# The vector-matrix product of the modulation in a two-block transformer: from VectorE's running sums to TensorE's broadcast weights

### What is the reference?

```python
D_MODEL, DEPTH, SEQ, D_FF = 1024, 2, 512, 4096

def first_block(x, mem, ...):
    for layer in range(DEPTH):
        ...                                   # three kinds of attention, then attention to mem
        h = rms_norm(x, ffn_norm_g[layer])
        x = x + jnp.square(jax.nn.relu(h @ w_ff1[layer])) @ w_ff2[layer]
    return x

def second_block(x, c, ada_w, ada_b, ...):
    cond = jax.nn.silu(c)                     # (1, 1024)
    for i in range(DEPTH):
        mod = (cond @ ada_w[i] + ada_b[i])[:, None, :]      # ada_w[i]: (1024, 6144)
        sh1, sc1, g1, sh2, sc2, g2 = jnp.split(mod, 6, axis=-1)
        h = rmsnorm(x, norm_mix[i]) * (1 + sc1) + sh1
        ...                                   # windowed or dilated attention
        x = x + g1 * y
        h = rmsnorm(x, norm_ffn[i]) * (1 + sc2) + sh2
        x = x + g2 * swiglu(h, ffn_w_in[i], ffn_w_out[i])
    return rmsnorm(x, final_norm)
```

### Which lines change?

The product moves to TensorE. The weights of a matmul are now one element of `silu(c)` per partition, broadcast to 32 columns, and what streams is the panel of `ada_w` itself, 256 float32 columns. Four panels go to four groups of 32 output rows of bank 7, and 8 matmuls each sum over all 1024 features. So a layer has 6 sets of 32 matmuls, after the steps 5, 10, ... 30. ScalarE copies the 128 x 256 result to SBUF, TensorE transposes it in two squares one step later, and VectorE adds one column of each group to `mods`. The loads are rearranged to four panels a set. Apart from that, `su_ri` is split into two semaphores in the setup; the work there is the same.

```diff
--- before.py
+++ after.py
@@ -80,9 +80,10 @@
 ST_END = ST_B + 2
 
 
-ADA_HALVES = 12
-ADA_LOADS = [[(0, 0)], [(0, 1)], [(1, 0)], [(1, 1)]] + [
-    [(h, g) for h in range(2, ADA_HALVES) for g in range(2) if 2 * h + 3 + g == x] for x in range(4, 31)]
+ADA_SETS = 6
+ADA_AT = (5, 10, 15, 20, 25, 30)
+ADA_LOADS = [[(0, 1)], [(0, 2)], [(0, 3)], [(0, 0)]] + [
+    [(n, g) for n in range(1, ADA_SETS) for g in range(4) if 5 * n + 3 + min(g, 2) == x] for x in range(4, 31)]
 Y_FEED = (1, 2, 3, 4, 21, 22, 23, 24)
 OUT_FEED = (7, 8, 9, 16, 17, 18, 19, 20)
 BANKS = 4
@@ -212,10 +213,10 @@
         self.split_hi = sem("split_hi")
         self.split_done = sem("split_done")
         self.panels_begun = sem("panels_begun")
-        self.ada_in = [sem("ada_in0"), sem("ada_in1")]
+        self.ada_in = sem("ada_in")
         self.ada_mm = sem("ada_mm")
         self.ada_row = sem("ada_row")
-        self.ada_sum = sem("ada_sum")
+        self.ada_tr = sem("ada_tr")
         self.ada_add = sem("ada_add")
         self.left_pe = sem("left_pe")
         self.left_act = sem("left_act")
@@ -244,6 +245,7 @@
         self.su_xc = sem("su_xc")
         self.su_act = sem("su_act")
         self.su_ri = sem("su_ri")
+        self.su_memn = sem("su_memn")
         self.su_rb = sem("su_rb")
         self.su_t5 = sem("su_t5")
         self.su_lam = sem("su_lam")
@@ -517,11 +519,11 @@
         pafin = PA[:, 96:104]
 
         ada_panel = lambda g: PROJ[:, 4 * g:4 * g + 4, :].rearrange("p a n -> p (a n)")
-        ada_row = RS[:, 0, :]
-
-        def ada_pair(h, k):
-
-            return PROJ[:, 8 * (h % 2):8 * (h % 2) + 8, :].rearrange("p a n -> p (a n)").rearrange("p (g x) -> p g x", g=2)[:, :, 256 * k:256 * k + 256]
+        ada_row = RS[:, 0, 0:256]
+
+        def ada_copies(c):
+
+            return [n for n, x in enumerate(ADA_AT) if min(x // 2 + 1, FF_CHUNKS - 1) == c]
 
         def da_steps(u):
 
@@ -739,14 +741,14 @@
 
                 def modulation(x):
 
-                    for h, g in ADA_LOADS[x]:
-                        if h >= 2:
-                            sp.wait_ge(s.ada_sum, KT * (L * ADA_HALVES + h - 1))
-                        else:
+                    for n, g in ADA_LOADS[x]:
+                        if n and g == 0:
+                            sp.wait_ge(s.ada_mm, L * ADA_SETS + n)
+                        if not n:
                             sp.wait_ge(s.g_tile, L * G_LAYER + G_MQ + 2)
-                        c0 = 512 * h + 256 * g
-                        sp.dma_start(ada_panel(2 * (h % 2) + g).rearrange("p (k c) -> p k c", k=KT),
-                                     t["ada_w_2"][L, :, c0:c0 + 256].rearrange("(k p) c -> p k c", p=P)).then_inc(s.ada_in[h % 2], 16)
+                        c0 = 1024 * n + 256 * g
+                        sp.dma_start(ada_panel(g).rearrange("p (k c) -> p k c", k=KT),
+                                     t["ada_w_2"][L, :, c0:c0 + 256].rearrange("(k p) c -> p k c", p=P)).then_inc(s.ada_in, 16)
 
                 panel(0, base + PN_FF, KT, 256, t["w_ff1"][L, :, 0:256])
                 for c in range(FF_CHUNKS - 1):
@@ -1057,7 +1059,7 @@
             pe.transpose(PS[:, 4, 0:112], PROJ[0:112, 14, 0:P], C[0:112, C_ID:C_ID + 112])
             pe.transpose(PS[:, 4, 112:208], PROJ[0:96, 14, P:2 * P], C[0:96, C_ID:C_ID + 96])
             pe.transpose(PS[:, 4, 208:232], PROJ[0:24, 14, 2 * P:3 * P], C[0:24, C_ID:C_ID + 24]).then_inc(s.su_rowc, 1)
-            pe.wait_ge(s.su_ri, 1 + MT)
+            pe.wait_ge(s.su_memn, MT)
             for f in range(KT):
                 pe.wait_ge(s.su_xc, KT + f - BANKS + 1)
                 for i in range(MT):
@@ -1618,12 +1620,24 @@
                             ins = mm(bank, WH[b][:, col:col + P], U[:, c % 2, k, 0, :], start=False, stop=k == 1)
                         ins.then_inc(s.f_tile, 1)
 
-                def ada(h):
-
-                    pe.wait_ge(s.ada_row, L * ADA_HALVES + h + 1)
-                    for j in range(4):
-                        ins = mm(PS[:, 7, j:j + 1], ada_row[:, P * j:P * j + P], ones[:, 0:1], start=True, stop=True)
+                def ada(n):
+
+                    at = L * ADA_SETS + n
+                    pe.wait_ge(s.ada_in, 64 * (at + 1))
+                    if at:
+                        pe.wait_ge(s.ada_add, at)
+                    for k in range(KT):
+                        for q in range(4):
+                            ins = mm(PS[32 * q:32 * q + 32, 7, 0:256], SM[:, SM_C + k:SM_C + k + 1].to_broadcast([P, 32]),
+                                     ada_panel(q)[:, 256 * k:256 * k + 256], start=k == 0, stop=k == KT - 1)
                     ins.then_inc(s.ada_mm, 1)
+
+                def ada_turn(n):
+                    at = L * ADA_SETS + n
+                    pe.wait_ge(s.ada_row, at + 1)
+                    for j in range(2):
+                        ins = pe.transpose(PS[:, 7, 256 + j * P:256 + j * P + P], ada_row[:, j * P:j * P + P], ident)
+                    ins.then_inc(s.ada_tr, 1)
 
                 begin(pb + PN_FF)
                 for k in range(KT):
@@ -1647,8 +1661,10 @@
                         down(c)
                     elif c < FF_CHUNKS - 1:
                         up(c + 1)
-                    if x % 2 == 0 and 0 <= c - 2 < ADA_HALVES:
-                        ada(c - 2)
+                    if x in ADA_AT:
+                        ada(ADA_AT.index(x))
+                    if x - 1 in ADA_AT:
+                        ada_turn(ADA_AT.index(x - 1))
                 pe.drain().then_inc(s.left_pe, 1)
 
 
@@ -2336,14 +2352,14 @@
                 act.wait_ge(s.nbc, nn + 2)
                 f(RS[:, 1, :], PS[:, 7, :], ACT.Copy).then_inc(raw.rs, 1)
                 for c in range(FF_CHUNKS):
-                    if 0 <= c - 3 < ADA_HALVES:
-                        act.wait_ge(s.ada_sum, KT * (L * ADA_HALVES + c - 2))
-                        f(ada_row, PS[:, 7, :], ACT.Copy).then_inc(s.ada_row, 1)
                     for j in range(2):
                         act.wait_ge(s.g_evac, gb + c * 2 + (G_FF + j + 5))
                         f(PS[:, 2 * (c % 2) + j, :], SQ[:, j, :], ACT.Square).then_inc(s.u_in, 1)
                         act.wait_ge(s.u_in, L * 32 + 2 * c + j + 1)
                         f(U[:, c % 2, j, 0, :], PS[:, 2 * (c % 2) + j, :], ACT.Copy).then_inc(s.uhi, 1)
+                    for n in ada_copies(c):
+                        act.wait_ge(s.ada_mm, L * ADA_SETS + n + 1)
+                        f(ada_row, PS[:, 7, 0:256], ACT.Copy).then_inc(s.ada_row, 1)
                 act.drain().then_inc(s.left_act, 1)
 
 
@@ -2586,7 +2602,7 @@
             v.wait_ge(s.su_ri, 1)
             for i in range(MT):
                 row = projf[:, 4096 + i * D:4096 + (i + 1) * D]
-                v.tensor_scalar(row, row, SM[:, SM_MS + i:SM_MS + i + 1], None, ALU.mult).then_inc(s.su_ri, 1)
+                v.tensor_scalar(row, row, SM[:, SM_MS + i:SM_MS + i + 1], None, ALU.mult).then_inc(s.su_memn, 1)
             for i in range(KT):
                 v.wait_ge(s.su_tr, KT + i + 1)
                 v.tensor_copy(MEMT[:, i, :], PS[:, i % BANKS, 0:N_MEM]).then_inc(s.su_xc, 1)
@@ -2811,32 +2827,17 @@
                         v.wait_ge(s.uhi, L * 32 + c * 2 + (j + 1))
                         v.tensor_tensor(U[:, e, j, 1, :], PS[:, 2 * e + j, :], U[:, e, j, 0, :].bitcast(F32), ALU.subtract).then_inc(s.ulo, 1)
 
-                def ada(h):
-
-                    acc = PS[:, 7, :].rearrange("p (g x) -> p g x", g=2)
-                    if L or h:
-                        v.wait_ge(s.ada_add, L * ADA_HALVES + h)
-                    v.wait_ge(s.ada_in[h % 2], 32 * (L * ADA_HALVES // 2 + h // 2 + 1))
-                    for k in range(KT):
-                        by = SM[:, SM_C + k:SM_C + k + 1]
-                        if k:
-                            v.wait_ge(s.ada_sum, KT * (L * ADA_HALVES + h) + k)
-                            v.scalar_tensor_tensor(acc, ada_pair(h, k), by, acc, ALU.mult, ALU.add).then_inc(s.ada_sum, 1)
-                        else:
-                            v.tensor_scalar(acc, ada_pair(h, k), by, None, ALU.mult).then_inc(s.ada_sum, 1)
-
                 lo(0, 0)
                 for c in range(FF_CHUNKS):
-                    if 0 <= c - 2 < ADA_HALVES:
-                        ada(c - 2)
                     if c < FF_CHUNKS - 1:
                         lo(c + 1, (c + 1) % 2)
                     for i in range(KT):
                         residual(i, BANKS + (c * 8 + i) % 3, s.f_tile, s.f_evac, L * F_LAYER + F_MIX + c * 8 + i)
-                    if 0 <= c - 2 < ADA_HALVES:
-                        m = mods[:, L, 4 * (c - 2):4 * (c - 2) + 4]
-                        v.wait_ge(s.ada_mm, L * ADA_HALVES + c - 1)
-                        v.tensor_tensor(m, m, PS[:, 7, 0:4], ALU.add).then_inc(s.ada_add, 1)
+                    for n in ada_copies(c):
+                        v.wait_ge(s.ada_tr, L * ADA_SETS + n + 1)
```

(3 more changed lines are left out.)

### What did one profiled run look like?

One profiled execution on the slowest core, in us unless ns is written; L12 is line 12 of the kernel. 1 busy time (PEld: TensorE's weight loads), 2 busy tenths in 40 slices (PEclk: granted clock), 3 DMA queues, 4 the chain that ended last, 5 costly groups with the idle time before them and its releaser, 6 DMA issues.

```text
span 2812.1 us, 35502 instructions
## 1 busy us (share of the span) xinstructions
PE 2648.6 (94%) x14709; PEld 2108.1 (75%) x14709; DVE 1142.8 (41%) x1991; ACT 684.9 (24%) x1345; POOL 1295.4 (46%) x520
## 2 busy tenths in 40 slices
PE   6998988999989989889999899899999899899998
PEld 4877656888878776668888766688888787688886
DVE  4244254566642442545666424422322234322223
ACT  3234343111112343431111134310000233200101
POOL 3543023555556430235555462365656431365662
PEclk8999898999999998999999999999999999999999
DMA  5321012455423210134554210223222221122221
GB/s 197 90 70 46 16 60 92 148 191 183 150 90 90 70 46 16 61 98 151 186 180 152 83 66 33 70 90 101 93 96 98 67 65 35 56 94 96 98 90 59
DMA packets 221949, 265.36 MB, mean 94 GB/s; under 512 B 19200, under 2 KB 196952, under 8 KB 221688
## 3 DMA queue, kind: packets, MB, share of 16 engines
q1 hardware_dynamic: 219432, 256.84, 28.6%
q10 hardware_dynamic: 2384, 6.62, 0.7%
HBM read 258.72 MB, written 4.72 MB: 94 GB/s over the span
## 4 chain that ended last, share of the span: by engine, by line
PE 91%; DVE 4%; ACT 3%; issue 1%; DMA 0%; POOL 0%; DVEq 0%; SPq 0%; ACTq 0%
PE PS L925 9%; PE PS L928 9%; PE PS L929 9%; PE PS L1614 4%; PE PS L893 4%; PE PS L897 4%; PE PS L898 4%; PE PS L1618 4%; PE PS L1617 4%; PE PS L1157 1%; PE PS L1255 1%; PE PS L1161 1%; PE PS L1160 1%; PE PS L909 1%; PE PS L1887 1%; PE PS L912 1%
## 5 line engine op out<-in xcount | busy, mean ns | idle before, releaser
L817 POOL TENSOR_SCALAR WH<-RAW 128x2048 fp32r<-128x2048 f32 x178 | 341.8, 1920 | 1267.7 <-issue 1014.8
L819 POOL TENSOR_TENSOR WL<-RAW,WH 128x2048 fp32r<-128x2048 f32 x178 | 821.4, 4615 | 14.8
L925 PE MATMUL PS<-Hh,WL 128*128 128x512 f32 x1152 | 448.6, 389 | 0.0
L928 PE MATMUL PS<-Hl,WH 128*128 128x512 f32 x1152 | 448.2, 389 | 0.0
L929 PE MATMUL PS<-Hh,WH 128*128 128x512 f32 x1152 | 448.2, 389 | 0.0
L2499 DVE SCALAR_TENSOR_TENSOR X<-PS,X 128x512 f32<-128x512 f32 x304 | 209.1, 689 | 231.4 <-PE PS L1618 137.4
L925 PEld LDWEIGHTS PS<-Hh,WL 128*128 128x128 f32 x1152 | 216.2, 188 | 45.4 <-issue 0.4
L929 PEld LDWEIGHTS PS<-Hh,WH 128*128 128x128 f32 x1152 | 216.2, 188 | 45.0
L928 PEld LDWEIGHTS PS<-Hl,WH 128*128 128x128 f32 x1152 | 216.2, 188 | 44.6
L2849 DVE TENSOR_TENSOR PS<-SQ,PS 128x512 f32<-128x512 f32 x44 | 30.6, 696 | 435.4 <-PE PS L929 435.4
L1614 PE MATMUL PS<-U,WL 128*128 128x512 f32 x512 | 202.0, 395 | 0.0
(11 more groups left out here) (484 smaller groups left out, 4821.4 us busy)
## 6 DMA issues: line engine op xcount, KB each, us to landing
RAW<-in_w_ff SPq DMA_DIRECT2D x64, 1024.0 KB, 5.5
PROJ<-in_ada_w SPq DMA_DIRECT2D x48, 1024.0 KB, 8.4
RAW<-in_ffn_w_in SPq DMA_DIRECT2D x44, 1024.0 KB, 5.1
RAW<-in_ffn_w_out SPq DMA_DIRECT2D x22, 1024.0 KB, 4.9
RAW<-in_w_in SPq DMA_DIRECT2D x20, 1024.0 KB, 5.4
RAW<-in_w_out SPq DMA_DIRECT2D x8, 1024.0 KB, 5.0
RAW<-in_a_w_in SPq DMA_DIRECT2D x6, 1024.0 KB, 4.9
RAW<-in_b_w_in SPq DMA_DIRECT2D x12, 512.0 KB, 4.6
```

The lines of the kernel that those rows point to most:

```text
L817: pool.tensor_scalar(WH[b][:, :], RAW[b][:, :], 1.0, 1.0, ALU.mult, ALU.mult).then_inc(s.split_hi, 1)
L819: pool.tensor_tensor(WL[b][:, :], RAW[b][:, :], WH[b][:, :].bitcast(F32), ALU.subtract).then_inc(s.split_done, 1)
L925: ins = mm(bank, WL[b][:, col:col + P], Hh[:, k, :], start=k == 0, stop=False)
L928: mm(bank, WH[b][:, col:col + P], Hl[:, k, :], start=False, stop=False)
```

### How fast was the old version?

| | before |
|---|---|
| median of 3 runs | 2816.16 us (2813.85 to 2816.96) |
| the profiled execution | 2813.85 us, span 2812.1 us |
| mean granted TensorE clock | 0.967 |
| TensorE matmul busy | 2648.6 us (94%) |
| TensorE weight load busy | 2108.1 us (75%), overlaps the matmuls |
| VectorE busy | 1142.8 us (41%) |
| ScalarE busy | 684.9 us (24%) |
| GpSimd busy | 1295.4 us (46%) |
| chain that ended last | PE 91%, DVE 4%, ACT 3%, issue 1% |
| loads of `ada_w` | 48, 1024 KB each, 8.4 us from issue to landing |

### Did it help?

Change in run time: +0.82%.

| | before | after |
|---|---|---|
| median | 2816.56 us of 4 runs (2813.85 to 2821.14) | 2842.88 us of 4 runs (2836.33 to 2843.88) |
| ratio to before | | 1.0082, 95% interval 1.0065 to 1.0099 |
| the profiled execution | 2813.85 us, span 2812.1 us | 2835.13 us, span 2833.2 us |
| mean granted clock | 0.967 | 0.968 |
| TensorE matmul busy | 2648.6 us | 2674.2 us |

The kernel became slower: 26.3 us by the medians, 23 us by the ratio, whose interval is 18 to 28 us. The medians are of few runs. The record has ten of the kernel after, from 2835.13 to 2843.88 us with a median of 2840.4, so the decimals of a difference of medians mean little. VectorE lost 150 us of busy time.

A forecast was written before the change was run, and what follows sets the result against it. TensorE was taken to bound the feed-forward stages. 12 x 4.7 = 56 us added less 22 removed made it 34 us slower: 2850 us, range 2839 to 2866; chance of slower 0.94.

The forecast's parts named there:

- What bounds the stage: Feed-forward stages: TensorE sets the time, busy 100.00 of 100.00 us; removing VectorE's 127.0 us of accumulating steps returns almost nothing.
- What is removed: TensorE in the feed-forward stages: 24 groups of four one-column products go, about 0.91 us each, 22 us in all.
- What a set costs: TensorE, 12 added sets of 32 float32 products, 256 columns each: 3.8 to 4.6 us a set, taken as 4.0.
- the changes between kinds of work: TensorE, at each added set: switching between kinds of work adds about 0.25 us.
- the price of the streaming: TensorE, 8192 columns a set through four overlapping row groups: 0.46 to 0.57 ns a column, taken as 4.0 us.
- The upper bound: Set price on TensorE at 0.57 ns a column, from products going through four groups of 32 rows: 4.6 us.
- The lower bound: Set price on TensorE at 0.46 ns a column, half of the two-group price: 3.8 us.
- The transposes: TensorE, two transposes a set, priced like two of the four removed one-column products: 0.45 us added a set.
- The sum: Whole kernel: 12 x 4.7 = 56 us added, 22 removed, 34 us slower.
- The loads: Panel loads keep their number and size and have some steps of lead; no new wait expected.

### Why was the prediction right, and which of its terms were too large?

The main cause: in the two feed-forward stages TensorE is never idle, so whatever it is given is added to the time, and whatever leaves VectorE is not taken off it. The change gives TensorE 12 sets of products at 3.79 us and 12 pairs of transposes at 0.23 us, and takes away 24 groups of one-column products at 0.91 us: 45.5 + 2.8 - 21.8 = 26.5 us. In the traces each of the two stages grew from 365.1 to 377.8 us, 25.4 us together. The medians of the runs differ by 26.3 us and the ratio makes it 23 (18 to 28), so the count lies inside the interval of the runs and 1.1 us above the traces; that it meets the medians so closely is partly luck. With the products of the sets cut to one eighth, the kernel took 2804.16 us against 2842.88.

**What bounds the stage.** The prediction said TensorE, and that the 127 us of VectorE's sums lie beside the path. Right: with seven eighths of those sums left out of the kernel before, a stage took 365.1 us as before, and the whole kernel 0.9997 times its time (0.9981 to 1.0013).

**What is removed.** The prediction read 0.91 us for a group of four one-column products from the distance between the neighbours' starts, 22 us for 24. Right: 0.91 us is what each of the 24 cost, and with one product of four left, a group costs 0.23 us and the kernel took 16.9 us less. The distance is what counts, not the 0.95 us that the profile prints as the duration of the records.

**What a set costs.** The prediction took 4.0 us, from a range of 3.8 to 4.6 us, and 0.25 us more for the changes between kinds of work: 4.25 us. It was 3.79 us in all. With one eighth of the products a set cost 0.78 us, so a round of four products costs 0.43 us, and 0.35 us of the 3.79 is the entering and leaving. The term that was too large is the price of the streaming. From the start of a set's first product to the start of the matmul behind it (531.49 to 535.08 us) the trace has 3.59 us, 0.44 ns a column, where the prediction had 4.0 and its lower bound was 3.8. The other 0.20 us lies at the two borders, where it had 0.25. One part of the excess is a reading: the prediction took the printed duration of the row with two groups, 2.38 us, where the distance to the next instruction's start is 2.31:
```profile
1093.11 2.38 PE L1339 MATMUL PS<-ATT,ARENA 128*64 128x512 f32 x16
1095.42 0.49 PE L1405 MATMUL PS<-ARENA,PROJ 64*128 64x128 f32 x4
```
The four groups overlap completely: four products of 256 columns start together and the next four follow 0.43 us later, the time that one product takes alone when a set is issued group by group. The upper bound came from a row of the kernel before with four groups and only 128 columns, 0.57 ns a column; it was dear because its four rounds of records stand 0.11 us apart, 0.44 us in all, and the other 0.14 us of its 0.58 is the price of entering and leaving, spread over 8 products only. The lower bound, half of what a column costs with two groups and long products, 0.46 ns a column or 3.8 us a set, was the nearer one, and still above the 3.59 us. That it equals the 3.79 us of a whole set with its borders is luck. The Trainium skill, "TensorEngine Tiling (Array Packing)", Key Properties, says that different tiles can load weights and multiply in parallel; the trace agrees, with four records in 20 ns. Its table of speedups names up to 4 for 32 columns. Inside a set the trace shows 4: a round of four products takes 0.43 us, and so does one product by itself. Over whole sets, with the products of a group issued one behind the other, it shows 3 (11.63 against 3.79 us), since entering and leaving cost the same in both and the borders between groups overlap too.

**The transposes.** The prediction priced them like two of the one-column products, 0.45 us a pair. This step missed by half: a pair costs 0.23 us. Each one-column product leaves two records and costs 0.23 us; each transpose leaves one record and costs 0.11 us. The Trainium skill, "FP8 and Floating Point Precision", TensorE Precision Notes, puts a true float32 product at four passes through the array. The trace agrees for the products: 432 ns for 256 columns, where a matmul of split parts with 512 columns starts every 227 ns, is 1.69 against 0.44 ns a column, 3.8 times as much. The transposes do not pay it: 0.11 us for 128 columns is half of what those products take for as many.

**The sum.** 12 x 4.7 = 56 us were forecast as added and 12 x 4.02 = 48 us were. The difference of 8 us is the whole distance between the 34 us forecast and the 26 measured: 5.5 us from the sets with their borders (12 x 0.46, of which 0.41 is the streaming), 2.6 us from the transposes (12 x 0.22). Both terms were too large, so their errors added up and did not cancel.

**The loads.** No new wait was forecast. None appeared: no wait of TensorE stands in the two stages of the kernel after. The count of the work gives 365.1 + 6 x 4.02 - 12 x 0.91 = 378.3 us for one stage, and 377.8 were measured. Of the 0.5 us between them, 0.2 is the last pair of transposes, which lies outside the distance measured. Another 0.3 is what taking the one-column products away gave beyond the count: with three of the four left out, a stage lost 8.5 us where the count says 8.2.

### What carries over to other kernels?

Before work moves from one engine to another, ask which of the two is never idle in that stage: here 150 us taken from an engine with slack bought nothing, and 48 us given to the full one, less the 22 us it was spared, made the kernel 26 us slower. Price a product by the distance between the starts of the neighbours around it, in a row with the same width of columns and the same order of groups, and count the price of entering and leaving a different kind of work once per batch. Short float32 products that each load 128 columns of weights are dear (which part of such a product costs the time, no run here isolates): four one-column products cost as much as two rounds of four products with 256 columns over 32 columns of weights.

### What did the runs show of the hardware that was not expected?

The order of the groups in a set is worth a factor of three with nothing else changed: 3.79 us with the groups in the inner loop, 11.63 us with them in the outer one, 92 us of the kernel's time.

VectorE and GpSimd seem to hold each other up in the setup, and which of them loses differs between profiles. Kernel before, then kernel after, timeline of both engines in the same piece of work:
```profile
51.66 4.80 DVE L2614 SCALAR_TENSOR_TENSOR PROJR<-MEMT,PA,PROJR 128x256 fp32r<-128x256 f32 x1
51.68 4.50 POOL L819 TENSOR_TENSOR WL<-RAW,WH 128x2048 fp32r<-128x2048 f32 x1
```
```profile
49.79 5.26 POOL L819 TENSOR_SCALAR WH<-RAW 128x2048 fp32r<-128x2048 f32 x1 [20.06 <-PE PS L1085]
51.09 0.48 DVE L2630 SCALAR_TENSOR_TENSOR PROJR<-MEMT,PA,PROJR 128x256 fp32r<-128x256 f32 x1
```
In the kernel before, a VectorE instruction that otherwise takes 0.48 us lasts 4.80 us, until GpSimd's subtraction ends, and TensorE waits 3.72 us for it. So it is in the profiles of the four experiments, which hold both versions of the setup. In the profile after, GpSimd's first instruction of this stretch takes 5.26 us, where the instruction of this line takes 1.93 on average, while VectorE runs through a row of its short ones. TensorE then has its data in time, which is the larger part of the 5.9 us by which the first feed-forward stage begins earlier. The Trainium skill, "SBUF — State Buffer", Who interferes with whom, describes a port pair that VectorE and GpSimd share and that one of them holds for a whole instruction while the other waits. The 4.80 us in the kernel before fit that; in the profile after GpSimd is held up across several instructions of VectorE, not one. No run here isolates the cause. A pair of profiles can differ by some microseconds for this reason and through the granted clock outside the stages, so the cost of the change was read stage by stage.
